# Gate applied to the output tiles, modulation in place and later, and two layers joined without a barrier, in a two-layer decoder trunk on eight cores

### What is the reference?

```python
# x (8, 2048, 1024), two layers; per layer: shift, scale, gate = split(silu(c) @ ada_w + ada_b)
for layer in range(2):
    h = rms_norm(x, norm_g[layer]) * (1.0 + scale) + shift
    y = conformer_conv_mixer(h, ...) if layer == 0 else dilated_attention_mixer(h, ...)
    x = x + gate * y

def conformer_conv_mixer(h, w_in, conv_w, conv_b, ln_g, ln_b, w_out):
    val, glu_gate, z = jnp.split(h @ w_in, 3, axis=-1)
    u = causal_depthwise_conv(val * sigmoid(glu_gate), conv_w) + conv_b      # width 31
    u = silu(layer_norm(u, ln_g, ln_b))
    return (u * silu(z)) @ w_out

def dilated_attention_mixer(h, w_in, q_norm, k_norm, w_out):
    # q, k, v for three (window, dilation) groups and one z, 16 heads of 64; q and k are RMS-normed;
    # causal windows (128,1), (512,4), (2048,16) with ALiBi; groups merged by softmax denominators
    return (o * silu(z)) @ w_out
```

### What was edited?

- Start: the hT blocks of layer 0 are transposed and evicted raw (`hT_raw`); the modulation products come after blocks 1 and 3; ScalarE and VectorE then modulate hT in place, half of the channels each. The loads of x no longer wait for the modulation weights.
- Convolution: the four `later` products (the gate of layer 0) leave it; all 16 now run in the tail, from iteration 2 (before: 12, from iteration 7). The read-back of the convolution's rows goes from the queue of SyncE to that of ScalarE.
- Output: the weights are loaded as they are, in bf16; VectorE multiplies each output tile by the gate (`gated_out`) and then adds it (`residual`). In the tail the multiplication stands between the two halves of the layer norm's arithmetic.
- Joint: no barrier; the fourth block's transposes for layer 1 run in steps 4 to 7 of layer 1. They are products with the identity, written with a stride of 4, and are evicted by ScalarE and VectorE in turn.

The core of the diff:

```diff
 # TensorE
+                if l == 0:
+                    take(pb, "hT_raw", 8 * tg + c + 1)
+                else:
+                    take(pb, ("hT_act", "hT_dve")[c % 2], 16 + 4 * tg + c // 2 + 1)
...
+                        mm = e.matmul(banks[pb][:, j:512:4], lhsT=src, rhs=ident, start=True, stop=True,
+                                      skip_group_check=True)
...
-        modulation()
-        transposes(0, 0, xn0[0])
+        for tg in range(4):
+            transposes(0, tg, xn0[tg % 2])
+            if tg % 2 == 1:
+                modulation(tg // 2)
...
-            if n in LATER_AT:
-                later(LATER_AT[n], 4 + (n - CONV_LAG + 1) % 2)
...
-            if 4 <= n - LATER_Z + 4 < len(LATER):
-                later(n - LATER_Z + 4, 6 + (n - LATER_Z) % 2)
+            if 0 <= n - LATER_Z < len(LATER):
+                later(n - LATER_Z, 6 + n % 2)
             t4, k = divmod(n - TURN_LAG, 8)
-            if t4 >= 0 and k < 4:
+            if 0 <= t4 < 3 and k < 4:
                 transposes(1, t4, xn1, (2 * k, 2 * k + 1))
             if 0 <= n - OUT_LAG < 32:
                 out_tile0(n - OUT_LAG)
-        e.drain().then_inc(sem["end_l0"], 1)
 # VectorE, the tail of layer 0
+        def gated_out(n):
+            half = n % 2
+            e.wait_ge(sem["out_mm"], n + 1)
...
+            e.tensor_tensor(out=og0[:, :], in0=banks[4 + n % 2][:, :],
+                            in1=gate_rep[:, 0, half * 512:(half + 1) * 512], op=ALU.mult).then_inc(sem["og"], 1)
+
         def residual(n):
             tt, half = divmod(n, 2)
-            e.wait_ge(sem["out_mm"], n + 1)
-            e.tensor_tensor(out=xs[:, tt, half * 512:(half + 1) * 512], in0=banks[4 + n % 2][:, :],
+            e.wait_ge(sem["og"], n + 1)
+            e.tensor_tensor(out=xs[:, tt, half * 512:(half + 1) * 512], in0=og0[:, :],
                             in1=xs[:, tt, half * 512:(half + 1) * 512], op=ALU.add).then_inc(sem["x_add"], 1)
 
         for n in range(TAIL):
+            m = n - OUT_LAG
             if n < 32:
                 normalised(n)
+            if 0 <= m < 32:
+                gated_out(m)
+            if n < 32:
+                normalised_sum(n)
+            if 0 <= m < 32:
+                residual(m)
             if 1 <= n < 33:
                 gate_product(n - 1)
-            if 0 <= n - OUT_LAG < 32:
-                residual(n - OUT_LAG)
...
 # SyncE's and GpSimd's queues
-            if co >= 0 and j == 3:
-                for k in range(4):
-                    e.wait_ge(c_out[k], 16 * (co + 1))
-                e.dma_start(out=cTb[:, co, :].rearrange("p (q i) -> p q i", q=16),
...
-        for kc in (1, 3, 4, 5, 6, 7):
-            e.wait_ge(wo0_in[kc % 4], 16 * (kc // 4 + 1))
-            e.tensor_tensor(out=wog0[:, kc, :], in0=stg0[kc % 4], in1=gate_rep[:, 0, :], op=ALU.mult).then_inc(sem["wog_pool"], 1)
...
+        for kc in range(8):
+            if kc == 4:
+                load_later(2)
+                load_later(3)
+            e.dma_start(out=wo0s[:, kc, :], in_=wo0_d[kc * 128:(kc + 1) * 128, :]).then_inc(sem["wo0_in"], 16)
+        for k in range(4, len(LATER)):
             load_later(k)
```

More of the change, by code:

```diff
@@ L86 @@
 Z_AHEAD, OUT_LAG, TURN_LAG = 6, 9, 22
-TAIL = TURN_LAG + 8 * 3 + 4
+TAIL = TURN_LAG + 8 * 2 + 5
+LAST_TURN = 4
 LATER = [(0, 2, j) for j in range(4)] + [(1, part, j) for part in range(3) for j in range(4)]
-LATER_AT = {2 * k + 6: k for k in range(4)}
-LATER_Z = 7
+LATER_Z = 2
 GATES_BEFORE = [0]
@@ L262, in build @@
     S2 = ar.alloc([S], F32)
-    t1 = [ar.alloc([512], F32) for _ in range(2)]
+    t1 = ar.alloc([512], F32)
+    og0 = ar.alloc([512], F32)
     t2 = [ar.alloc([512], F32) for _ in range(2)]
@@ L266, in build @@
     szt = [ar.alloc([512], BF16) for _ in range(4)]
-    wog0 = ar.alloc([8, D], BF16)
+    wo0s = ar.alloc([8, D], BF16)
     ar.reset()
-    uT = ar.alloc([S], BF16)
     q0 = [ar.alloc([S], BF16) for _ in range(2)]
     k0 = ar.alloc([S], BF16)
+    VT = ar.alloc([S], BF16)
+    sqt = [ar.alloc([512], BF16) for _ in range(2)]
+    sdt = [ar.alloc([512], F32) for _ in range(2)]
     qr = {(g, h): ar.alloc([NREG, 512], BF16) for g in (1, 2) for h in range(2)}
     kr = {g: ar.alloc([NREG, 512], BF16) for g in (1, 2)}
+    w1sl = w1sl + [ar.alloc([8, 128], BF16) for _ in range(4)]
+    assert ar.off <= mark0
+    ar.reset(mark0)
+    P0 = [ar.alloc([31 * 128], BF16) for _ in range(2)]
+    uT = ar.alloc([S], BF16)
     Vt = [ar.alloc([16, 192], BF16) for _ in range(3)]
     Em = [top_em0, ar.alloc([6, 256], BF16)]
-    w1sl = w1sl + [ar.alloc([8, 128], BF16) for _ in range(6)]
+    w1sl = w1sl + [ar.alloc([8, 128], BF16) for _ in range(2)]
     sz1 = gate_rep[:, 0, :].bitcast(BF16)
-    sqt = [ar.alloc([512], BF16) for _ in range(2)]
-    sdt = [ar.alloc([512], F32) for _ in range(2)]
-    P0 = [ar.alloc([31 * 128], BF16) for _ in range(2)]
     PT = [ar.alloc([512], BF16) for _ in range(4)]
@@ L286, in build @@
     ot = ar.alloc([512], F32)
-    VT = ar.alloc([S], BF16)
-    wog1 = [w1sl[i].rearrange("p a b -> p (a b)") for i in (0, 1, 2, 3, 4, 5, 6, 7)]
-    stg1 = [q0[0].bitcast(F32), k0.bitcast(F32)]
+    wo1s = [w1sl[i].rearrange("p a b -> p (a b)") for i in (0, 1, 2, 3, 4, 5, 6, 7)]
+    og1 = [ot, rd]
     def sp_program(e):
@@ L389, in columns, with modulation @@
             return mm
[L391 to L399, removed]
+        def modulation(part):
+            e.wait_ge(ada_in[part], 64)
+            if part == 0:
+                e.wait_ge(sem["sc2h"], 1)
+            take(part, "modT", part + 1)
+            for j in range(4):
+                mm = columns(adaslot[part][j], part, 4 * j)
+            mm.then_inc(sem["mod_mm"], 1)
         def later(k, b):
@@ L443, in ag_tile @@
             if cc == 0:
-                e.wait_ge(sem["hT_dve"], 8 * r + 8)
+                e.wait_ge(sem["hT_act"], 4 * r + 4)
+                e.wait_ge(sem["hT_dve"], 4 * r + 4)
             take(pa, "u", n + 1)
@@ L495, in out_tile0 @@
             if n == 0:
-                e.wait_ge(sem["wog_pool"], 6)
-                e.wait_ge(sem["wog_dve"], 2)
+                e.wait_ge(sem["wo0_in"], 128)
             pb = 4 + n % 2
-            take(pb, "x_add", n + 1)
+            take(pb, "og", n + 1)
             for kc in range(8):
                 mm = e.matmul(banks[pb][:, :], lhsT=cTb[:, kc, tt * 128:(tt + 1) * 128],
-                              rhs=wog0[:, kc, (n % 2) * 512:(n % 2 + 1) * 512], start=(kc == 0), stop=(kc == 7))
+                              rhs=wo0s[:, kc, (n % 2) * 512:(n % 2 + 1) * 512], start=(kc == 0), stop=(kc == 7))
             mm.then_inc(sem["out_mm"], 1)
@@ L553, in project @@
             if hp == 0 and it < 12:
-                e.wait_ge(sem["hT_act"], 8 * (r + 1))
+                e.wait_ge(sem["hT_act"], 16 + 4 * (r + 1))
+                e.wait_ge(sem["hT_dve"], 16 + 4 * (r + 1))
             b = it % 4
@@ L631, in pe_program @@
                 project(t)
+            if 0 <= t - LAST_TURN < 4:
+                transposes(1, 3, xn1, (2 * (t - LAST_TURN), 2 * (t - LAST_TURN) + 1))
             if pack_at(t - LAG):
@@ L651, in pe_program @@
                     mm = e.matmul(banks[pb][:, :], lhsT=src[:, 512 * (tt // 4) + tt % 4:512 * (tt // 4 + 1):4],
-                                  rhs=wog1[kc][:, half * 512:(half + 1) * 512], start=(kc == 0), stop=(kc == 7))
+                                  rhs=wo1s[kc][:, half * 512:(half + 1) * 512], start=(kc == 0), stop=(kc == 7))
                 mm.then_inc(sem["out_mm"], 1)
@@ L691, in act_program, with hT_scale, rows_back @@
         e.activation(out=sc2[:, :, 1], in_=cT[:, :], func=AF.Silu).then_inc(sem["silu_c"], 1)
-        norm_stats(0, xn0[0])
-        norm_stats(1, xn0[1])
+        for tg in range(4):
+            norm_stats(tg, xn0[tg % 2])
+        def hT_scale(tg):
+            if tg == 0:
+                e.wait_ge(sem["modA"], 1)
+            for c in range(0, 8, 2):
+                dst = hT[:, c, tg * 512:(tg + 1) * 512]
+                e.wait_ge(sem["hT_raw"], 8 * tg + c + 1)
+                e.activation(out=dst, in_=dst, func=AF.Identity,
+                             scale=modA[:, 0, c:c + 1], bias=modT[:, 0, c:c + 1]).then_inc(sem["hT_act"], 1)
+        def rows_back(cc):
+            for j in range(4):
+                e.wait_ge(c_out[j], 16 * (cc + 1))
+            e.dma_start(out=cTb[:, cc, :].rearrange("p (q i) -> p q i", q=16),
+                        in_=c_d[cc].rearrange("(q a) g i -> (a g) q i", a=8)).then_inc(sem["c_moved"], 16)
+        hT_scale(0)
         e.wait_ge(sem["vecs_in"], 16)
         for n in range(32 + CONV_LAG):
+            if n < 3:
+                hT_scale(n + 1)
             if n < 32:
@@ L711, in act_program @@
                              func=AF.Square).then_inc(sem["csq"], 1)
+                if m >= 4 and m % 4 == 0:
+                    rows_back(m // 4 - 1)
+        rows_back(7)
         def silu_z(n):
@@ L744, in act_program @@
```

(120 more changed lines are left out.)

69 lines of the change are left out of this document (12 added, 57 removed).

### What does the profiler show before the change?

The page is one execution under the profiler, slowest core; times in us unless marked ns, Lnnn a source line. Parts: engine busy times, 40 slices in busy tenths (PEclk is TensorE's granted clock), DMA queues, the critical chain, the costliest instruction groups (busy, mean ns, idle before and its releaser), DMA issues.

```text
span 1364.4 us, 27215 instructions; the slowest of 8 cores (1346.2 to 1364.4 us)
## 1 busy us (share of the span) xinstructions
PE 1149.9 (84%) x8866; PEld 674.5 (49%) x9024; DVE 776.0 (57%) x1272; ACT 823.4 (60%) x1340; POOL 184.6 (14%) x190
## 2 busy tenths in 40 slices
PE   0578779728987699999998999999999999998788
PEld 0335445404443246556556556556556556556444
DVE  1345546456764245665665666656656756757633
ACT  2331122304488667877877877877877877787500
POOL 2232323240311200000000000000000000004100
PEclk9989899968998799999999999999999999999789
DMA  9946766564700310220220220220221221203323
GB/s 177 251 99 134 154 146 140 123 185 81 120 1 0 59 30 11 48 51 10 47 52 10 47 51 13 44 51 16 42 51 17 40 51 17 40 9 109 124 93 154
DMA packets 73445, 98.97 MB, mean 73 GB/s; under 512 B 38336, under 2 KB 47328, under 8 KB 73312
## 3 DMA queue, kind: packets, MB, share of 16 engines
q0 software_dynamic: 19728, 44.67, 20.1%
q1 hardware_dynamic: 53584, 52.57, 13.1%
HBM read 121.42 MB, written 20.46 MB: 104 GB/s over the span
## 4 chain that ended last, share of the span: by engine, by line
PE 62%; DMA 12%; ACT 11%; issue 9%; DVE 4%; SPq 1%; POOL 1%; ACTq 0%; DVEq 0%; POOLq 0%
PE bank L574 27%; DMA conv_in<-arena 7%; PE bank L561 6%; PE bank L602 5%; PE bank L651 4%; PE bank L541 4%; PE bank L625 4%; DMA arena<-ada_w 4%; PE bank L449 3%; PE bank L487 3%; PE bank L501 2%; PE bank L620 2%; ACT arena L758 2%; ACT arena L768 2%; ACT hT L685 1%
## 5 line engine op out<-in xcount | busy, mean ns | idle before, releaser
L574 PE MATMUL bank<-hT,arena 128*128 128x512 bf16 x1946 | 486.9, 382 | 5.5 <-ACT hT L685 0.8
L574 PEld LDWEIGHTS bank<-hT,arena 128*128 128x128 bf16 x2048 | 200.6, 100 | 184.5 <-issue 4.3
L789 ACT ACTIVATE arena<-bank 128x512 bf16<-128x512 f32 (+1 forms) x320 | 179.6, 561 | 31.0 <-PE bank L602 30.7
L758 ACT ACTIVATE arena<-bank,epsb 128x512 f32<-128x512 f32 x192 | 131.9, 687 | 109.8 <-PE bank L541 105.0
L1038 DVE SCALAR_TENSOR_TENSOR arena<-bank,gq,arena 128x512 bf16<-128x512 f32 x96 | 84.8, 883 | 159.9 <-ACT arena L761 159.9
L561 PE MATMUL bank<-arena,hT 128*128 128x128 bf16 x2048 | 135.2, 219 | 6.1 <-issue 5.5
L602 PE MATMUL bank<-arena 128*128 128x256 bf16 (+1 forms) x768 | 119.4, 251 | 22.2 <-ACT arena L789 22.0
L761 ACT ACTIVATE arena<-arena 128x512 f32<-128x512 f32 x192 | 121.1, 631 | 18.1 <-ACT arena L758 0.7
L449 PE MATMUL bank<-hT,arena 128*128 128x512 bf16 x503 | 123.4, 401 | 7.2 <-DVE hT L884 6.2
L561 PEld LDWEIGHTS bank<-arena,hT 128*128 128x128 bf16 x2048 | 125.2, 106 | 8.0
L768 ACT ACTIVATE arena<-bank 128x512 bf16<-128x512 f32 x192 | 112.8, 588 | 22.0 <-PE bank L574 20.6
(11 more groups left out here) (98 smaller groups left out, 1418.0 us busy)
## 6 DMA issues: line engine op xcount, KB each, us to landing
arena<-w POOLq DMA_DIRECT2D x80, 256.0 KB, 4.5
arena<-ada_w POOLq DMA_DIRECT2D x24, 512.0 KB, 6.4
xs<-x SPq DMA_DIRECT2D x16, 512.0 KB, 13.3
arena<-wo SPq DMA_DIRECT2D x16, 512.0 KB, 4.3
y<-xs SPq DMA_DIRECT2D x16, 512.0 KB, 2.6
arena<-w POOLq DMA_DIRECT2D x8, 512.0 KB, 6.5
conv_in<-arena SPq DMA_DIRECT2D x32, 128.0 KB, 4.5
arena<-conv_in SPq DMA_DIRECT2D x32, 128.0 KB, 2.7
```

Source lines behind the costliest of these rows:

```text
L574: mm = e.matmul(banks[b][:, :], lhsT=w[:, dc, :], rhs=hT[:, dc, r * 512:(r + 1) * 512], start=(dc == 0), stop=(dc == 7))
L758: e.activation(out=sdt[n % 2][:, :], in_=banks[4][:, :], func=AF.Ln, scale=1.0 / 64, bias=epsb[:, 0:1]).then_inc(sem["ln_q"], 1)
L789: e.activation(out=dst, in_=banks[5][:, 0:tot], func=AF.Exp).then_inc(sem["pexp"], 1)
```

### How long did it take before?

| what | before |
|---|---|
| time, median of 3 runs | 1368.28 us (1362.4 to 1458.71) |
| the profiled execution: its own time, its span | 1366.09 us, 1364.4 us |
| spans of the 8 cores | 1346.2 to 1364.4 us |
| busy: PE / DVE / ACT / POOL | 1149.9 (84%) / 776.0 (57%) / 823.4 (60%) / 184.6 (14%) us |
| chain that ended last | PE 62%, DMA 12%, ACT 11%, issue 9%, DVE 4% |

### Did it help?

The edit cost 7.5% of the run time.

The changed kernel takes 1468.51 us (median of 4 runs, 1467.67 to 1470.57) against 1367.64 us before: 1.0753 times as long, 95% interval 1.072 to 1.0787, about 101 us more. The medians are of all runs of a kernel, while ratios compare fast runs alone: where a run fell in the slower state (one die at a lower granted clock), the median of the fast runs is up to 2.3 us lower. The profiled execution has a span of 1465.8 us on its slowest core, the cores lie between 1451.4 and 1465.8 us, and the mean granted TensorE clock (the share of the full clock that the chip lets TensorE have) is 0.929 to 0.939, against 0.955 to 0.967 before.

What follows compares the result with a forecast made beforehand. Layer 1, about 900 us, hardly changes, so layer 0 decides, its tail set by TensorE. Losses, gains and a later end, +66 - 47 + 1 = +20 on about 1366, gave 1386 us, between 1352 and 1410.

Steps and rivals of the forecast that it cites:

- the ring: Tail of layer 0: VectorE's wait for output product n-9 delays freeing z product n+7's bank; +54 us over 16 iterations.
- The ring's idle time: Tail of layer 0: four VectorE passes, one SiLU and semaphores leave TensorE idle 3.4 us on each of 16 iterations.
- VectorE's longer work after the last z product: End of layer 0's tail: VectorE works longer once z products are done, 5 us more.
- The start: Kernel's beginning: first product waits longer, but then four tiles run without a stop; -8 us.
- The convolution: Layer 0's convolution: loses the 6.78 us wait for modulation weights and four products, with a freer SyncE queue; -17 us.
- The output weights and the late modulation: Around layer 0's tail: 8.52 us output-weight wait goes, -8 us; four more modulation products and loads, +7 us.
- The joint and the end: Layer barrier, TensorE mostly idle from 442 to 458.56 us: joining gives back 14 us; last output tile ends 1 us later.

### Why was the prediction wrong: the ring was seen, its price and the longer start were not?

The forecast was 1386 us, between 1352 and 1410; measured were 1468.51 us, against 1367.64 before.

**The main cause.** In the tail of layer 0, VectorE waits for output product n-9 before it finishes normalisation n and the gate product, and ScalarE's SiLU of z tile n+3, behind that gate product, frees the PSUM bank that TensorE's next product writes. So TensorE stands still while VectorE makes four passes and ScalarE one: 3.50 us in nearly every iteration. The stretch with both kinds of product, z and output, took 147.1 instead of 65.8 us. Putting the wait behind the gate product, with every operation kept, brought the changed kernel from 1468.5 to 1390.1 us; moving only the wait in the kernel before brought that one from 1369.75 to 1439.8 us (one run).

**The ring's idle time: right.** The forecast put it at 3.4 us in each of 16 iterations, 54 us. The trace shows 3.50 us before nearly every z product of the stretch, 57.2 us in all before 16 of them.

**What the idle time does to the clock: left out.** The forecast took TensorE's products at the length that they had before. With the gaps, the granted clock of the stretch is 0.77 instead of 1.00, and groups of 8 z products take up to 3.57 us, as at 1.2 GHz, instead of 1.89, as at 2.4 GHz. The stretch grew by 81.3 us, 24 more than its waits. When 12 unused products filled most of each gap, the clock was 0.98 and the kernel 28 us faster (one run), 23.5 of them in this stretch. The Trainium skill, page "TensorE: Matmul & The Clock Gate", section "HAM oscillation — how this bites in real kernels", describes a loop in which a wait for DMA in every tile brings the clock down tile after tile. The trace agrees in that a wait in every iteration, here for ScalarE, went with 0.77 against 1.00, though not every iteration ran at the lower clock.

**A second ring: not seen.** The forecast gave 5 us to VectorE's longer work after the last z product; the stretch from there to the last output product grew by 23.6 us, from 49.7 to 73.3. Half of the evictions of transposed tiles went to VectorE, behind its wait for the output product, while TensorE issues the transposes ahead of that product; it then waits up to 2.7 us for the eviction. In the kernel with the wait behind the gate product this stretch took 69.1 us; with the eviction put first as well, 55.8 us, and the kernel 1.0027 times the one before (0.9997 to 1.0058). The remaining 6 us were not traced to a cause.

**The start: a loss where a gain was forecast.** The forecast was -8 us: a later first product, then four blocks without a stop. All four blocks and both modulation parts now go before the first value product, which starts at 83.0 instead of 50.0 us. The chain that ended last waits there for tiles of x until 66.7 us, a tile of x landing 34.1 us after its issue instead of 13.3 (median), now that x and the modulation weights load at once:
```profile
22.92 43.79 DMA xs<-x
```
On the slowest core of each kernel, TensorE's waits ahead of the first value product grew from 42.3 to 64.4 us. Before, only the first block stood there, and the other three came between value products. Which part of the start costs what was not tried.

**The convolution: the waits went, as forecast.** The forecast was -17 us. On the same cores TensorE's waits from the first value product to the end of the statistics fell from 38.6 to 21.8 us, by 16.8: the 7.4 us for modulation weights are gone and the 13.4 us for evictions of hT fell to 1.8, while those for the rows' transfers hardly changed (13.3 and 13.1). So of the 27.3 us by which that stretch is shorter, part is work and waits that moved into the start. Taken together, from the start to the end of the convolution's statistics the kernel took 5.7 us more (268.6 instead of 262.9), where -25 was forecast.

**The output weights and the late modulation: gain smaller, price larger.** The forecast was -8 us for the wait for output weights that goes, and +7 for four more modulation products; measured were -6.2 us to the first z product after the statistics and +12.9 from there to the first output product. Ahead of it, TensorE waits 11.2 us for modulation weights (0.6 before), up to 7.1 us at a time: four loads more stand there, through two buffers.

**The joint and the end: right.** Joining the layers was put at -14 us and gave -13.0. From the last product to the end of the span it is now 5.2 instead of 3.8 us, 1.4 more against 1 forecast. Layer 1 itself is unchanged, 841.3 and 841.6 us.

In sum, the forecast's losses of +66 became +118 (81.3 + 23.6 + 12.9 from the first z product after the statistics on), and its gains of -47 became -13.5 (start and convolution +5.7, to that z product -6.2, joint -13.0). These are medians of the cores of one execution each, and their sum, 104, lies near the 101 us between the medians of the times. The steps that failed, by size: the start, put at a gain, which with the convolution came out 31 us above the forecast; the ring's gaps turned into time at the old clock, 81.3 us where 54 were forecast, 27 us; the second ring, 19 us; and the late modulation, 6 us. With VectorE's two orders mended and the longer start kept, the kernel took 1.0027 times as long as the one before: the start ate gains that were forecast, and the loss itself is the two rings.

One case shows a ring that costs less beyond its idle time: in the kernel before with only the residual moved, gaps of 2.93 us left the granted clock at 0.92 and most products at 1.89 us, and the stretch grew by 59.8 us, of which 46.4 are these waits.

### What carries over to other kernels?

When a wait is moved within an engine's loop, follow what stands behind it in the order of that engine until it comes back to the engine that is waited for, and count the iterations of slack in that ring: none, and each pass in it is paid in full, in every iteration. An instruction that is issued late on one engine should not be consumed ahead of work that the same engine needs for its next step; the order on the consumer should be that on the producer (transposes, then output product). And price a gap on TensorE twice, once as idle time and once as slower products after it.

### What did the runs show of the hardware?

- Regular gaps of 3.50 us in iterations of 9.6 us (mean) went with a granted clock of 0.77 over the stretch; gaps of 2.93 us in iterations of 7.9 us with 0.92; gaps of about 0.9 us with 0.98. So one pass of VectorE more in the ring, 0.6 us, went together with a clearly lower clock. The length of a gap alone does not decide it: behind the same 3.50 us, 8 z products took 3.57 us at one place and 1.89 at another. What does was not tried.
- Work that nobody needs made the kernel faster: 156 unused products of 512 columns, 28 us less (one run, 1440.75 us against a median of 1468.51).
- A product with the identity, written to f32 with a stride of four, takes 1.6 to 1.7 times as long as the transpose that it replaces: 8 of 128 columns 1.04 us instead of 0.61, 4 of them 0.60 instead of 0.38, all at the high clock. Which of the two, type or stride, makes it was not tried.
